# Conv inputs as whole fp32 products with stationary weights, and the conv gate, the three gates and the conv output in split form, in an eight-core diffusion block

## The chip, the cores and the metric

The kernel runs on the eight cores of one Trainium2 chip. Each core computes 128 of the 1024 tokens (16 grid rows of 8 columns) and needs keys and values of all 1280 tokens. The cores exchange nothing. The metric is the device time of the slowest core in microseconds (us). TensorE (PE), VectorE (DVE), ScalarE (ACT), GpSimd (POOL) and the DMA queue of SyncE (SP) each run their own list in order and meet at semaphores.

## The reference, cut to what matters

```python
h = rms_norm(x, norm_mix_pre) * (1 + mod1) + mod0          # x: 1024 tokens, 1024 channels
p = h @ w_in                                                # cx | cb | cc | q | k | v | g | ga | gb
y_conv = (p_cb * conv_rows(p_cc * p_cx, conv_w, conv_b)) @ w_conv_out   # 3 taps along the 64 columns
o = retention(q, k, v) forwards + backwards                 # 4 heads, every token and 256 of context
y_ret = (silu(p_g) * rms_norm(o)) @ w_ret_out
merged = sigmoid(p_ga) * y_conv + sigmoid(p_gb) * y_ret
x = x + mod2 * rms_norm(merged @ w_o, norm_mix_post)
x = x + mod5 * rms_norm(conv_ffn(rms_norm(x) * ...), norm_ffn_post)     # w_up, taps along rows, w_down
```

`mod` is `silu(c) @ w_ada + b_ada`. Everything is fp32. At the edge of a core's 8 columns the row convolution needs the column beside it: 2 x 16 halo tokens per core, whose product `cc * cx` is zero where the grid ends.

## The kernel before

**Blocks.** Every weight matrix comes in blocks of 128 x 1024 fp32 (512 KB). `STAGES` (line 66) numbers those that a product reads: `ka` 4 and `kb` 4 (keys), `q` 8, `cx` 16 (conv inputs cx and cc), `cb` 8 (conv gate), `ga` 8, `co` 8 (conv output), `gb` 8, `g` 16, then `xn` (tokens), `v`, `ro`, `wo`, `up`, `dn`. `RAW` (line 87) is the order of all loads, with the blocks of `w_ada` between them: `ADA_AFTER` puts 12 behind kb1, 2 behind kb2, 6 behind kb3, 4 among cx8 to cx11, and 8 among `gb`. SP issues them in this order (line 472), each into the buffer that `HOME` names; before it, SP waits for whoever used that buffer last. There are six `raw` buffers, and `LATE_SLOTS` more that join later (`JOINS`).

**Two forms of a product.** In split form ACT rounds a block to `w_hi` (line 557), DVE subtracts for `w_lo` (line 987), and PE makes three fast products (`product`, lines 1452 to 1454). There are four pairs of w_hi and w_lo (`SLOT`): a block is rounded when PE is done with the block four split ones earlier (`BEFORE`). In whole form (`NATIVE`, line 103) PE reads the fp32 block as it landed and makes one slow product (line 1472), with no work for ACT and DVE. Before, `q` is whole, and every fourth block of cb, ga, co, gb, g, v and up.

**Conv inputs.** A split block of `cx` is a moving operand of 512 channels against stationary own tokens (`hz_hi`, `hz_lo`); `halo_product` (line 1620) adds two products of 512 columns for the halo tokens. Results stand with tokens on partitions. DVE multiplies them to `p_n` and `ph_n`, PE transposes these (line 1483, events "p" and "ph" of `AFTER`), ACT copies them to `p_t` and applies the centre tap (`cv_y`), DVE the side taps (`conv_taps`).

**Keys and scores.** A key block makes two or three jobs (`keys`). `scores(h)` (line 1560) is 20 products of kbuf and q_t in three chunks of 8, 8 and 4 (`CHUNKS`), in two PSUM banks in turn: the third chunk waits (`sc_ev`) until `decay_scores(h)` on DVE (line 1147) has read the first. `key_modulation` (line 1487) turns eight summed w_ada blocks into columns. `rotate(h, n)` on DVE applies the rotary tables.

```python
            scores(0)
            for j in range(18, 22):
                keys(j)
            scores(1)
            key_modulation(0)
```

Of the kernel before, what the change touches and what calls it, by code (L numbers as in the profile page):

```python
# [102 lines left out]
NATIVE = {U[name] + i for name, count in STAGES if name in ("q", "cb", "ga", "co", "gb", "g", "v", "up") for i in range(count)  # L103
          if name == "q" or i % 4 == 3}
# [3 lines left out]
for _s in range(N_SPLIT):  # L108
    if _s in NATIVE:
        SLOT.append(None)  # L110
        BEFORE.append(-1)
        continue
    _n = _split_before[_s]
    SLOT.append(_n % SLOTS if _s < U["up"] else FFN_RING[(_n - _split_before[U["up"]]) % FFN_SLOTS])
    BEFORE.append(_holder.get(SLOT[_s], -1))
    _holder[SLOT[_s]] = _s
HI_N = [sum(1 for _t in range(_s + 1) if _t not in NATIVE) for _s in range(N_SPLIT)]
for _s in range(N_SPLIT):
# [3 lines left out]
    AHEAD.append(_t)  # L122
# [43 lines left out]
def _tokens(g, *ks):  # L166
# [10 lines left out]
              11: {0: [("shift", 0)], 3: _tokens(4, 0), 4: _tokens(4, 1), 5: _tokens(4, 2), 6: _tokens(4, 3), 7: _tokens(4, 4, 5)},  # L177
              12: {0: _tokens(4, 6), 1: _tokens(4, 7)}}
# [46 lines left out]
def build(nc, io):  # L225
    ps = nc.alloc_psum_tensor("ps", [P, 8, HALF], F32)

    def pair(n):
# [199 lines left out]
    with nc.Block() as block:  # L428
# [3 lines left out]
        def _(sp):  # L432
# [4 lines left out]
            for r, (kind, n) in enumerate(RAW):  # L437
# [100 lines left out]
        def _(act):  # L538
# [53 lines left out]
            def transposed_out(event):  # L592
# [12 lines left out]
                if kind == "p":  # L605
                    for k in range(4):
                        done = act.activation(p_t[:, 4 * b + k, :, 1:OWN_COLS + 1],
                                              bank[:, k * P:(k + 1) * P].rearrange("p (r j) -> p r j", j=OWN_COLS), ACT.Copy)
                    done.then_inc(tp_free[n % 4], 1)
                if kind == "ph":  # L610
                    sides = bank[:, 0:4 * HALO].rearrange("p (k s r) -> p k s r", k=4, s=2)
                    act.activation(p_t[:, tiles, :, 0], sides[:, :, 0, :], ACT.Copy).then_inc(cv_b, 1)
                    act.activation(p_t[:, tiles, :, OWN_COLS + 1], sides[:, :, 1, :], ACT.Copy).then_inc(tp_free[n % 4], 1)

                    freed(act, TP["p", b])
                    freed(act, n)
                    for k in range(4 * b, 4 * b + 4):
                        act.activation(cv_y[:, k, :, :], p_t[:, k, :, 1:OWN_COLS + 1], ACT.Identity,
                                       scale=vec[:, V_CW + KT + k:V_CW + KT + k + 1], bias=vec[:, V_CB + k:V_CB + k + 1]).then_inc(cv_b, 1)
# [116 lines left out]
            act.wait_ge(q_mul, 4)  # L736
            act.wait_ge(d_ok, HEADS)
# [1207 lines left out]
```

## Time and profile before

| | |
|---|---|
| time, median of 3 runs | 579.5 us (578.56 to 580.62) |
| the profiled execution's own time | 579.83 us |
| its span on core 4 (of the eight: 571.2 to 578.0) | 578.0 us |
| busy PE, DVE, ACT, POOL | 93%, 74%, 55%, 18% |
| chain that ended last | PE 53%, DVE 26%, DMA 10%, issue 5%, ACT 4% |
| loads | 136.88 MB, 237 GB/s over the span |

PE is busy nearly throughout, so its rows are read for three things: how long a product of each form takes from start to start, where PE waits, and where its granted clock is low. Matmul rows have modelled ends, hence durations are taken from one start to the next. The DMA line tells in which stretches loads come as fast as they can.

### The profile page before, as it was taken

Reading aid. Unit: us, or ns where it says so; the run is one execution under the profiler, and the core shown is the slowest. Engines: PE = TensorE matmul, PEld = TensorE weight load, DVE = VectorE, ACT = ScalarE, POOL = GpSimd, SP = SyncE. Lnnn points to the kernel's source line nnn. Section 1 sums busy time; section 2 is a strip of 40 time slices with the busy share of each in tenths; the row PEclk is TensorE's granted clock in tenths of the full one; section 3 lists DMA queues with packets and bytes.
Section 4 is the critical chain, followed back from the end, with each engine's and each line's share of the span. In section 5 each row is a group of like instructions: output and inputs, shape, how many; then the busy total and the mean of one; then the engine's idle time right before and its main releaser. Section 6 shows DMA issues by size and latency. Waiting matters only on the chain.

```text
span 578.0 us, 7124 instructions; the slowest of 8 cores (571.2 to 578.0 us)
## 1 busy us (share of the span) xinstructions
PE 534.8 (93%) x2492; PEld 400.7 (69%) x2492; DVE 425.3 (74%) x559; ACT 317.1 (55%) x486; POOL 106.3 (18%) x85
## 2 busy tenths in 40 slices
PE   3988999898999999899988999999899989999985
PEld 0168888857898878577656667886577757777664
DVE  1167962586855798985786546839997988999994
ACT  4177535931212262656545646227587689877772
POOL 1000000000000009930000000009600003666630
PEclk9999998899999999989998999999999999999999
DMA  8997540183873499979999999324899969999900
GB/s 215 261 333 255 181 146 10 64 243 121 235 240 110 147 324 348 329 234 276 328 336 328 322 337 322 115 77 148 255 277 325 344 217 318 325 337 324 326 3 36
DMA packets 37843, 136.88 MB, mean 237 GB/s; under 512 B 4208, under 2 KB 4592, under 8 KB 37680
## 3 DMA queue, kind: packets, MB, share of 16 engines
q1 hardware_dynamic: 37440, 134.59, 72.1%
q0 software_dynamic: 368, 1.84, 1.0%
q8 instruction: 20, 0.33, 0.2%
q14 instruction: 15, 0.12, 0.1%
HBM read 135.89 MB, written 0.52 MB: 236 GB/s over the span
## 4 chain that ended last, share of the span: by engine, by line
PE 53%; DVE 26%; DMA 10%; issue 5%; ACT 4%; DVEq 0%; SPq 0%; ACTq 0%
PE ps L1452 14%; PE ps L1454 13%; PE ps L1453 13%; DVE w_lo L987 13%; DMA raw<-w_ada_a 6%; DMA late<-w_g 4%; PE ps L1560 3%; PE ps L1472 3%; DVE ada_acc L975 2%; DVE u_y L1423 2%; PE ps L1487 2%; DVE u_y L1425 2%; PE ps L1483 2%; ACT w_hi L557 1%; DVE shift_acc L957 1%
## 5 line engine op out<-in xcount | busy, mean ns | idle before, releaser
L987 DVE TENSOR_TENSOR w_lo<-late,w_hi 128x1024 fp32r<-128x1024 f32 x89 | 119.5, 1367 | 22.4 <-ACT w_hi L557 21.2
L557 ACT ACTIVATE w_hi<-late 128x1024 fp32r<-128x1024 f32 x89 | 93.2, 1057 | 56.5 <-PE ps L1454 27.7
L987 DVE TENSOR_TENSOR w_lo<-raw,w_hi 128x1024 fp32r<-128x1024 f32 x62 | 83.4, 1357 | 18.8 <-ACT w_hi L557 18.3
L557 ACT ACTIVATE w_hi<-raw 128x1024 fp32r<-128x1024 f32 x62 | 65.2, 1057 | 31.7 <-PE ps L1454 12.2
L1452 PE MATMUL ps<-w_hi,hz_hi 128*128 128x512 f32 x92 | 41.5, 451 | 5.7 <-DVE w_lo L987 5.6
L510 POOL TENSOR_TENSOR z_lo<-z_sum,z_hi 128x512 fp32r<-128x512 f32 x7 | 11.8, 1716 | 140.5 <-ACT z_hi L812 140.4
L1453 PE MATMUL ps<-w_lo,hz_hi 128*128 128x512 f32 x92 | 37.3, 405 | 0.0
L1454 PE MATMUL ps<-w_hi,hz_lo 128*128 128x512 f32 x92 | 37.2, 404 | 0.0
L1452 PE MATMUL ps<-hx_hi,w_hi 128*128 128x256 f32 (+1 forms) x96 | 33.0, 344 | 1.1 <-DVE hx_lo L1007 1.0
L975 DVE SCALAR_TENSOR_TENSOR ada_acc<-raw,silu_c,ada_acc 128x1024 f32<-128x1024 f32 x24 | 31.2, 1299 | 3.3 <-DVE ada_acc L975 2.6
L1452 PE MATMUL ps<-a_hi,w_hi 128*128 128x512 f32 x80 | 31.7, 396 | 1.0 <-ACT z_sum L809 0.9
L501 POOL TENSOR_TENSOR asum<-a_sc 128x128 f32<-128x128 f32 x8 | 10.8, 1365 | 116.0 <-DVE kbuf L1138 116.0
L1453 PE MATMUL ps<-a_lo,w_hi 128*128 128x512 f32 x80 | 31.6, 395 | 0.0
L1454 PE MATMUL ps<-a_hi,w_lo 128*128 128x512 f32 x80 | 31.6, 395 | 0.0
L1452 PE MATMUL ps<-w_hi,h_hi 128*128 128x512 f32 x66 | 29.9, 453 | 1.5 <-DVE h_lo L1398 1.2
L1453 PE MATMUL ps<-hx_lo,w_hi 128*128 128x256 f32 (+1 forms) x96 | 30.6, 318 | 0.0
L1454 PE MATMUL ps<-hx_hi,w_lo 128*128 128x256 f32 (+1 forms) x96 | 30.6, 318 | 0.0
L1585 PE MATMUL ps<-raw,silu_c 128*2 128x512 f32 x32 | 19.1, 742 | 11.7 <-DMA raw<-w_ada_a 11.7
L532 POOL TENSOR_TENSOR a_raw<-u_y 128x256 f32<-128x256 f32 x11 | 12.7, 1154 | 91.6 <-ACT u_y L905 91.6
L1452 PEld LDWEIGHTS ps<-w_hi,hz_hi 128*128 128x128 f32 x92 | 17.7, 192 | 16.3 <-issue 5.8
L1452 PE MATMUL ps<-hy_hi,w_hi 128*128 128x512 f32 x64 | 26.1, 408 | 0.0
L1454 PE MATMUL ps<-w_hi,h_lo 128*128 128x512 f32 x66 | 25.8, 391 | 0.0
(284 smaller groups left out, 1326.7 us busy)
## 6 DMA issues: line engine op xcount, KB each, us to landing
late<-w_up SPq DMA_DIRECT2D x29, 512.0 KB, 9.5
raw<-w_ada_b SPq DMA_DIRECT2D x28, 512.0 KB, 7.1
raw<-w_ada_a SPq DMA_DIRECT2D x16, 512.0 KB, 12.1
raw<-w_up SPq DMA_DIRECT2D x15, 512.0 KB, 9.4
late<-w_dn SPq DMA_DIRECT2D x15, 512.0 KB, 9.0
tok<-tokens SPq DMA_DIRECT2D x10, 512.0 KB, 12.3
late<-w_v SPq DMA_DIRECT2D x10, 512.0 KB, 18.4
late<-w_ro SPq DMA_DIRECT2D x10, 512.0 KB, 4.8
```

The costliest lines, as they stand in the source:

```text
L510: pool.tensor_tensor(z_lo[:, d, :], z_sum[:, d, :], z_hi[:, d, :].bitcast(F32), ALU.subtract).then_inc(z_lo_ok_p, 1)
L532: pool.tensor_tensor(a_raw[b % 2][:, :, :], u1, u2, ALU.mult).then_inc(up_a, 1)
L557: act.activation(w_hi[SLOT[s]][:, :], raw[HOME[r]][:, :], ACT.Copy).then_inc(hi_done, 1)
L975: done = dve.scalar_tensor_tensor(acc[:, :], src[:, :], silu_c[:, k, 0:1], acc[:, :], ALU.mult, ALU.add)
L987: dve.tensor_tensor(lo[:, :], src[:, :], hi[:, :].bitcast(F32), ALU.subtract).then_inc(raw_used, 1)
L1423: done = dve.scalar_tensor_tensor(y[:, OWN_COLS:P], u[:, 0:P - OWN_COLS], w, y[:, OWN_COLS:P], ALU.mult, ALU.add)
L1452: pe.matmul(out, ah, bh, start=first, stop=False)
L1453: pe.matmul(out, ah, bl, start=False, stop=False)
L1454: return pe.matmul(out, al, bh, start=False, stop=last)
L1472: done = pe.matmul(ps[:, banks + r, :], full, raw[HOME[n]][:, r * HALF:(r + 1) * HALF], start=first, stop=last)
L1560: done = pe.matmul(ps[:, 6 + n % 2, j * P:(j + 1) * P], kbuf[:, 2 * (h % 2) + m, t * P:(t + 1) * P], q_t[:, 2 * h + m, :], start=(m == 0), ...
L1585: done = pe.matmul(ps[0:2, b, :], silu_c[:, k, :], raw[HOME[k]][:, b * HALF:(b + 1) * HALF], start=(k == 0), stop=(k == KT - 1))
```

## The change

Blocks of `cx` become whole: the fp32 block is now stationary, in tiles of 128 channels, and 160 tokens (128 own and 32 halo, `h_own`) move. Eight such products per block leave channels on partitions, so the transposes "p" and "ph", `halo_product` and the small DVE and ACT steps around them go away; `p_t` is written directly. The mask of the halo columns is made early (`mask_b`, `mask_row`) and multiplied into `h_own`. The whole blocks of cb, ga, co, gb and g (12 of them) become split. The first four blocks of `cx` are loaded early, into the space of the pairs 2 and 3 (so kb uses only pairs 0 and 1). The w_ada blocks move forward: 16 behind kb1, 8 behind kb3, 8 in pairs behind cx1, cx3, cx5, cx7. Events of the last token group start one job earlier, `decay_arguments` of all heads stand together, the rotation of head 1 stands behind the query's, and `key_modulation(1)` ahead of the last key jobs.

```diff
-for _n, _count in ((1, 12), (2, 2), (3, 6)):
+for _n, _count in ((1, 16), (3, 8)):
     ADA_AFTER[U["kb"] + _n] = _count
-for _n in range(8):
-    ADA_AFTER[U["gb"] + _n] = 1
-    if _n < 4:
-        ADA_AFTER[U["cx"] + 8 + _n] = 1
+for _n in range(4):
+    ADA_AFTER[U["cx"] + 2 * _n + 1] = 2
+
+EARLY = tuple(U["cx"] + _n for _n in range(4))
...
-NATIVE = {U[name] + i for name, count in STAGES if name in ("q", "cb", "ga", "co", "gb", "g", "v", "up") for i in range(count)
-          if name == "q" or i % 4 == 3}
+NATIVE = {U[name] + i for name, count in STAGES if name in ("q", "cx", "v", "up") for i in range(count)
+          if name in ("q", "cx") or i % 4 == 3}
...
-JOINS = {U["cx"] + 6 + n: n for n in range(8)}
-JOINS.update({U["cb"] + 6: 8, U["xn"] + 2: 9, U["up"] + 10: 10, U["up"] + 11: 11})
+JOINS = {U["cx"] + 10 + n: n for n in range(8)}
+JOINS.update({U["cb"] + 3: 9, U["cb"] + 6: 8, U["up"] + 10: 10, U["up"] + 11: 11})
...
-              11: {0: [("shift", 0)], 3: _tokens(4, 0), 4: _tokens(4, 1), 5: _tokens(4, 2), 6: _tokens(4, 3), 7: _tokens(4, 4, 5)},
-              12: {0: _tokens(4, 6), 1: _tokens(4, 7)}}
+              10: {3: [("shift", 0)], 5: _tokens(4, 0), 7: _tokens(4, 1)},
+              11: dict(zip(range(6), ([e] for e in _tokens(4, 2, 3, 4, 5, 6, 7))))}
...
-            some_lo(1, 0)
+            some_lo(1, 0, 1, 2)
             shift_through(0)
-            some_lo(1, 1, 2, 3)
+            some_lo(1, 3)
...
             lo_through(U["kb"] + 3)
+            raw_through(RAW_OF[U["kb"] + 3] + 3)
             decay_scores(2)
-            raw_through(RAW_OF[U["cx"]])
-            lo_through(U["cx"] + 2)
+            key_modulation(1)
+            raw_through(RAW_OF[U["kb"] + 3] + 7)
+            job_done(dve, JOB_OF[7, "X"])
+            dve.tensor_tensor(h_own[:, :, :], hz_hi[:, :, 0:P + HALO].bitcast(F32), hz_lo[:, :, 0:P + HALO].bitcast(F32), ALU.add).then_inc(own_ok, 1)
...
                         for r in range(2):
                             k = 2 * i + r
-                            w = weights(s, slice(r * HALF, (r + 1) * HALF))
-                            product(ps[:, 2 - 2 * m, :], own(k), w, k == 0, k == KT - 1)
-                            done = halo_product(3 - 2 * m, k, w)
+                            for t in range(4):
+                                done = pe.matmul(ps[:, 2 - 2 * m + t // 2, t % 2 * 2 * P:t % 2 * 2 * P + P + HALO],
+                                                 raw[HOME[n]][:, r * HALF + t * P:r * HALF + (t + 1) * P], h_own[:, k, :],
+                                                 start=(k == 0 and t % 2 == 0), stop=(k == KT - 1 and t % 2 == 1))
```

On PE, at the start of stage `cx`, these rows stood (one half block: three products of `product`, two for the halo):

```order
802 L1454 MATMUL ps<-w_hi_82,hz_lo 128x512
803 L1623 MATMUL ps<-w_hi_82,halo_hl 64x512
804 L1627 MATMUL ps<-w_lo_86,halo_hl 32x512
805 L1452 MATMUL ps<-w_hi_82,hz_hi 128x512
806 L1453 MATMUL ps<-w_lo_86,hz_hi 128x512
```

and these stand there now, one row to a block of eight products:

```order
801 L1460 MATMUL ps<-hy_hi,w_lo_88 128x512
802 L1637 MATMUL ps<-h_own,early_190 128x160 x8
803 L1637 MATMUL ps<-h_own,early_191 128x160 x8
804 L1637 MATMUL ps<-h_own,early_192 128x160 x8
805 L1637 MATMUL ps<-h_own,early_193 128x160 x8
806 L1637 MATMUL ps<-h_own,raw_77 128x160 x8
807 L1637 MATMUL ps<-h_own,raw_78 128x160 x8
```

Ten products of 512 moving columns per block became eight of 160 on fp32.

On DVE, behind the scores of head 0 and ahead of those of head 1 (a_sc is `decay_scores`, ada_acc a w_ada block, w_lo the split of kb2), before:

```order
100 L1147 SCALAR_TENSOR_TENSOR a_sc<-ps,a_sc 128x2x128
101 L1223 TENSOR_SCALAR halo_hl<-hz_lo 128x8x32
102 L973 TENSOR_SCALAR ada_acc_110<-raw_76,silu_c 128x1024
...
113 L975 SCALAR_TENSOR_TENSOR ada_acc_111<-raw_81,silu_c,ada_acc_111 128x1024
114 L987 TENSOR_TENSOR w_lo_88<-raw_76,w_hi_84 128x1024
115 L1147 SCALAR_TENSOR_TENSOR a_sc<-ps,a_sc 128x4x128 x2
```

and now, with the six operations of one `rotate` (rows 97 to 102) in between:

```order
96 L1145 SCALAR_TENSOR_TENSOR a_sc<-ps,a_sc 128x2x128
97 L1129 TENSOR_TENSOR rot_124<-kbuf,trig_k 128x512
...
103 L971 TENSOR_SCALAR ada_acc_111<-raw_77,silu_c 128x1024
...
118 L973 SCALAR_TENSOR_TENSOR ada_acc_112<-raw_80,silu_c,ada_acc_112 128x1024
119 L985 TENSOR_TENSOR w_lo_87<-raw_81,w_hi_83 128x1024
120 L1145 SCALAR_TENSOR_TENSOR a_sc<-ps,a_sc 128x4x128 x2
```

Between the two a_sc groups 12 w_ada blocks became 16, and half a rotation joined them.

On SP, around the ninth block of `cx`, now (raw_79 first holds a w_ada block, then cx8):

```order
80 L485 DMA raw_79<-w_ada_b 128x1024
81 L485 DMA raw_80<-w_ada_b 128x1024
82 L485 DMA raw_81<-w_cx 128x1024
83 L485 DMA raw_82<-w_cx 128x1024
84 L485 DMA raw_77<-w_ada_b 128x1024
85 L485 DMA raw_78<-w_ada_b 128x1024
86 L485 DMA raw_79<-w_cx 128x1024
87 L485 DMA raw_80<-w_cx 128x1024
88 L485 DMA late_178<-w_cx 128x1024
```

Behind cx8 no w_ada block is left; before, twelve stood behind that place.

## Rows read from the trace of the kernel before

**Rows 1.** The page's 40 slices of 14.45 us: DMA busy tenths, GB/s.

```profile
DMA  8997540183873499979999999324899969999900
GB/s 215 261 333 255 181 146 10 64 243 121 235 240 110 147 324 348 329 234 276 328 336 328 322 337 322 115 77 148 255 277 325 344 217 318 325 337 324 326 3 36
```

**Rows 2.** Stretches: PE, PEld, DVE, ACT, POOL busy us, granted clock, DMA share, GB/s.

```profile
201.70:248.80 47.10, 44.97 (x226) 32.63 (x225) 43.09 (x52) 23.91 (x34) 31.35 (x30) 1.00 1.01 332
...
302.00:333.00 31.00, 28.06 (x106) 19.20 (x105) 18.94 (x23) 19.47 (x19) 0.00 (x0) 0.94 1.00 326
```

**Rows 3.** PE in order of time (start, us, operation): paces of the forms.

```profile
163.19 4.63 PE L1560 MATMUL ps<-q_t,kbuf 128*128 128x128 f32 x40
167.80 1.92 PE L1487 MATMUL ps<-ones_r,ada_acc 128*128 128x1 f32 x16
169.57 0.37 PE L1452 MATMUL ps<-hz_hi,w_hi 128*128 128x258 f32 x1
...
204.00 0.40 PE L1452 MATMUL ps<-w_hi,hz_hi 128*128 128x512 f32 x1
204.23 0.40 PE L1453 MATMUL ps<-w_lo,hz_hi 128*128 128x512 f32 x1
...
263.23 1.88 PE L1472 MATMUL ps<-late,h_own 128*128 128x512 f32 x4
...
265.18 0.39 PE L1453 MATMUL ps<-w_lo,hz_hi 128*128 128x512 f32 x1
```

**Rows 4.** PE in order of time: its waits, and the start of stage xn.

```profile
50.33 0.44 PE L1483 MATMUL ps<-ident,tok 128*128 128x128 f32 x2 [1.45 <-DVE hx_lo L1007]
...
102.38 0.39 PE L1452 MATMUL ps<-hz_hi,w_hi 128*128 128x258 f32 x1 [1.80 <-DVE hz_lo L1010]
...
137.33 1.07 PE L1483 MATMUL ps<-ident,q_tmp 128*128 128x128 f32 x8 [1.14 <-DVE q_tmp L1220]
...
304.82 0.47 PE L1452 MATMUL ps<-w_hi,hz_hi 128*128 128x512 f32 x1 [2.13 <-DVE w_lo L987]
...
333.02 1.88 PE L1679 MATMUL ps<-asum,ones_r 128*128 128x512 f32 x4
335.06 0.47 PE L1452 MATMUL ps<-a_hi,w_hi 128*128 128x512 f32 x1 [0.15 <-issue]
```

**Rows 5.** Stretches of 4 us in which the granted clock (third from the end) is low.

```profile
104.00:108.00 4.00, 4.00 (x23) 4.00 (x22) 4.00 (x5) 3.23 (x8) 0.00 (x0) 0.57 0.00 0
...
305.00:309.00 4.00, 3.86 (x11) 2.58 (x11) 3.08 (x3) 1.09 (x2) 0.00 (x0) 0.60 1.03 339
```

**Rows 6.** DVE in order of time between the scores of heads 0 and 1.

```profile
144.62 0.75 DVE L973 TENSOR_SCALAR ada_acc<-raw,silu_c 128x1024 f32<-128x1024 f32 x1
...
156.14 0.75 DVE L973 TENSOR_SCALAR ada_acc<-raw,silu_c 128x1024 f32<-128x1024 f32 x1 [0.25 <-DVE ada_acc L975]
...
162.51 1.23 DVE L987 TENSOR_TENSOR w_lo<-raw,w_hi 128x1024 fp32r<-128x1024 f32 x1 [1.12 <-ACT w_hi L557]
165.17 0.69 DVE L1147 SCALAR_TENSOR_TENSOR a_sc<-ps,a_sc 128x512 f32<-128x512 f32 x1 [1.43 <-PE ps L1560]
```

**Rows 7.** ACT in order of time: roundings of gb4, g8, g12 and xn0, as they landed.

```profile
289.87 1.06 ACT L557 ACTIVATE w_hi<-late 128x1024 fp32r<-128x1024 f32 x1 [2.22 <-DMA late<-w_gb]
...
315.31 1.06 ACT L557 ACTIVATE w_hi<-raw 128x1024 fp32r<-128x1024 f32 x1 [2.12 <-DMA raw<-w_g]
...
322.77 1.06 ACT L557 ACTIVATE w_hi<-late 128x1024 fp32r<-128x1024 f32 x1 [3.87 <-DMA late<-w_g]
323.85 1.28 ACT L796 ACT_TABLE_LOAD   x1
...
328.48 1.15 ACT L554 ACTIVATE w_hi<-late,rinv 128x1024 fp32r<-128x1024 f32 x1 [0.42 <-DMA late<-tokens]
```

**Rows 8.** DMA issues by line: median us from issue to landing.

```profile
raw<-w_ada_b SPq DMA_DIRECT2D x28, 512.0 KB, 7.1
...
raw<-w_q SPq DMA_DIRECT2D x8, 512.0 KB, 3.6
```

More of the change, by code:

```diff
@@ L134 @@
         _queue.insert(0, RAW_SLOTS + JOINS[_s])
-    HOME.append(_queue.pop(0))
-    _queue.append(HOME[-1])
+    if _kind == "split" and _s in EARLY:
+        HOME.append(RAW_SLOTS + LATE_SLOTS + EARLY.index(_s))
+    else:
+        HOME.append(_queue.pop(0))
+        _queue.append(HOME[-1])
     HELD.append(_was.get(HOME[-1]))
@@ L363, in build @@
         raw.append(sb(f"late{8 + n}", [P, D], at))
+    for n in range(4):
+        raw.append(sb(f"early{n}", [P, D], W_AT + 4 * kb * (2 + n // 2 + SLOTS * (n % 2))))
     def sem(name):
@@ L604, in transposed_out, with centre_taps @@
                     act.activation(dst[:, tiles, :].rearrange("p k t -> p (k t)"), bank, ACT.Copy).then_inc(tp_free[n % 4], 1)
[L605 to L619, printed above, removed]
+            def centre_taps(b):
+                act.wait_ge(p_ok, 2 * b + 2)
+                for k in range(4 * b, 4 * b + 4):
+                    act.activation(cv_y[:, k, :, :], p_t[:, k, :, 1:OWN_COLS + 1], ACT.Identity,
+                                   scale=vec[:, V_CW + KT + k:V_CW + KT + k + 1], bias=vec[:, V_CB + k:V_CB + k + 1]).then_inc(cv_b, 1)
             def step(s):
@@ L1616, in _ @@
             scores(2)
+            key_modulation(1)
             for j in range(26, 28):
                 keys(j)
-            def halo_product(bank, k, w):
-                def both_parts(first, last):
-                    return pe.matmul(ps[0:2 * HALO, bank, :], halo_hl[:, k, :, :].rearrange("p s t -> p (s t)"), w[0], start=first, stop=last)
-                if k == 0:
-                    both_parts(True, False)
-                done = pe.matmul(ps[0:HALO, bank, :], halo_hl[:, k, 0, :], w[1], start=False, stop=False)
-                return both_parts(False, k == KT - 1) if k > 0 else done
-            pe.wait_ge(halo_ok, 2)
+            pe.wait_ge(halo_own, 1)
             for b in range(2):
@@ L1666, in _ @@
             for k in range(KT):
-                wide(U["gb"] + k, own(k), 0, k == 0, k == KT - 1, h_own[:, k, :])
-            for n in range(N_TP - 5, N_TP - 1):
+                wide(U["gb"] + k, own(k), 0, k == 0, k == KT - 1, h_own[:, k, 0:P])
+            for n in range(N_TP - 4, N_TP):
                 freed(pe, n)
@@ L1673, in _ @@
                 for k in range(KT):
-                    wide(U["g"] + 8 * blk + k, own(k), 4 - 2 * blk, k == 0, k == KT - 1, h_own[:, k, :])
-            freed(pe, N_TP - 1)
+                    wide(U["g"] + 8 * blk + k, own(k), 4 - 2 * blk, k == 0, k == KT - 1, h_own[:, k, 0:P])
             pe.wait_ge(as_add, HEADS * (NTOK - 1 + NCTX - 1))
```

161 lines of the change are left out of this document (78 added, 83 removed).

## The prediction

> **What bounds the kernel now.** I read the page's slices first [rows 1]: the DMA share is at 9 in the first slices, low between 130 and 200 us, and high again from 205 us on except around the attention sums. Then a table by stretch [rows 2]. From 201.7 to 248.8 us loads come at 332 GB/s while PE is busy 45 of 47 us: here both run at their rate. From 302 to 333 us loads come at 326 GB/s and PE is idle 2.9 of 31 us. There the loads are the bound: ACT rounds a block when it lands. gb4 was rounded at 289.87 us and xn0 at 328.48 us [rows 7], with 24 loads between them in the queue, so a block takes 38.61 / 24 = 1.61 us. Since 512 KB at 326 GB/s is 524.3 / 326 = 1.61 us, both agree. Elsewhere PE is the bound, with waits of 1.45, 1.80, 1.14 and 2.13 us [rows 4], and with stretches of some 4 us at a mean clock of 0.57 to 0.60 [rows 5]: part of them at 1.2 GHz instead of 2.4 GHz. One such stretch costs 4 x (1 - 0.58) = 1.7 us.
>
> **Paces.** From start to start [rows 3]: a fast product of 512 columns 204.23 - 204.00 = 0.23, with the next ones 0.2325 on average; so a split block (six) 1.395 us. A whole block: it starts at 263.23, and the second product of the block behind it at 265.18, one pace after that block's own start; so it takes 265.18 - 0.2325 - 263.23 = 1.72 us. A score product (fp32, 128 moving) is 4.63 / 20 = 0.232 us with its own stationary tile. Eight column sums take 169.57 - 167.80, 1.8 us.
>
> I now walk through the changed program in the trace's time.
>
> **1. Up to the query.** The two token steps that move ahead of the shift sums are those for which PE waited 1.45 us at 50.33 [rows 4]: -1.45 (at the least 0, if DVE is late next). The last token group's events start one job earlier, six of them spread over job 11, so its split is ready when job 12 wants it. The waits of 1.80 us at 102.38 and of 0.27 us behind it go, and with them I let the low clock at 104 to 108 us go [rows 4, 5]: -2.07 and -1.7 (0 if the clock falls anyway). The query's rotation no longer stands behind that of head 1: the 1.14 us at 137.33 go. Sum -6.4.
>
> **2. A new wait in the scores of head 1.** This is the price. PE needs the first chunk of head 1 read by DVE before it may write the third. Before, DVE had 12 w_ada blocks, the split of kb2 and nothing else in between, and came in time (165.17) [rows 6]. Now 16 w_ada blocks and half a rotation precede the read. Counted with PE's own shift of 1.14 us only: the scores start at 163.19 - 1.14 = 162.05, and 16 of 20 products end at 165.8. DVE is free behind head 0 at 144.62 - 1.14, less the halo copy that goes, 143.3; half a rotation is six operations like the read of 0.69 us, which overlap a little, 3.8 (147.1); eight w_ada blocks take 156.14 - 144.62 = 11.52 us, so 16 take 23.0 (170.1). kb2's load follows the eleventh w_ada block into its buffer (162.6) and lands 7 us later, as w_ada blocks in such a full ring do [rows 8]; rounding and splitting are 1.06 and 1.23 [rows 6, 7], hence 171.9, and the first chunk is read at 172.6. The wait is 172.6 - 165.8 = 6.8 us (5.5 if kb2 lands at once, 8 if every w_ada block takes a load's 1.61 us). Behind it I add one stretch of low clock, 1.7 us (0 to 1.7). What queues behind: the key sums of block 0, then kb2's jobs.
>
> **3. To the start of cx.** `key_modulation(1)` now stands ahead of cx (+1.7, taken from inside it). PE reaches cx at 201.7 - 6.4 + 6.8 + 1.7 + 1.7 = 205.5. DVE makes `h_own` behind the read of head 2, four w_ada blocks at 1.5 us and two adds, some 8.5 us, while PE has `key_modulation(1)` and the last two key jobs, 24 products each at about 0.23 us, some 12.7 us: no wait. The first four blocks of cx have long landed, in the empty queue of 130 to 145 us: nothing.
>
> **4. Stage cx.** Before, 160 fast products, 160 x 0.2325 = 37.2 us. Now 128 products of 160 fp32 columns. No row shows this form. From the score product by columns: 0.232 x 160 / 128 = 0.290, so 37.1 us. From the whole block at 1.72 us for 1024 columns: 160 x 1.72 / 1024 = 0.269, so 34.4. I take 37.1, whose tiles also change with every product. So the stage itself gains nothing; only its transposes behind it go. The ninth block may wait: its buffer is freed by a w_ada block that DVE takes only after the scores of head 3. PE: eight blocks 18.6 and the scores 4.5, so 228.6. DVE: scores start at 205.5 + 13.9 = 219.4, take 4.63 and the last read 0.4 more, then one w_ada block of 1.5: issue at 226.0, landing 3.6 us later [rows 8] at 229.6. Cx8 starts 1 us late, cx ends at 248.2, nearly where it did (248.8).
>
> **5. From cb to the end of g.** PE's work: 48 split blocks x 1.395 = 67.0, two column sums 3.6, transposes of cb 0.8, the last sums 2.04 [rows 4]: 73.4 us, so xn could start at 321.6 instead of 335.06. The twelve converted blocks give 12 x 0.325 = 3.9 of this; two low clocks [rows 5] and the waits are the rest. But each block is a load. Since cx8, the queue has no gap and no w_ada block: before, twelve stood behind that place, 12 x 1.61 = 19 us of loads. From cx8's landing, 55 loads to g15 at 1.61 are 88.6 us: 318.2. Rounding, splitting, the block and the sums add 1.06 + 1.23 + 1.4 + 2.0 = 5.7: 323.9. So the loads still end last, 2.3 us behind PE's own work. DVE has 48 x 1.23 = 59 and some 9 us of conv and gate steps, under 71. ACT's two table loads (1.28) with their function (1.06, as a rounding, 2.3 together) [rows 7] exceed by 0.7 us what the four pairs give as slack (3 x 1.395 - 1.06 - 1.23 - 0.3 = 1.6): +1.4, not hidden in my count. xn at 325.4.
>
> **6. Behind the start of xn** ten token blocks with 24 products each let the queue catch up in both kernels, as the GB/s fall to 77 [rows 1]; the rest is unchanged, 578.0 - 335.06 = 242.9.
>
> **Sum.** 335.06 - 325.4 = 9.7 us less; the profiled execution took 579.83, 1.8 over its span and 0.3 over the median of 579.5. 579.5 - 9.5, rounded, is 570 us.
>
> **A rule of the Trainium skill** bears on step 5. The rows show 326 GB/s in the loaded stretch, with all cores loading. The Trainium skill (HBM Reference, Specifications (TRN2)) gives about 358 GB/s effective per core. By that a block would take 1.46 us, an estimate from that page, 55 of them 80.5, and the loads would end before PE. The trace's own rate decides here, and the case "loads not last" below needs nothing from the page.
>
> **The rivals.**
> *Loads not last, clock not lost.* Loads at the 1.56 us of the better slices (337 GB/s) [rows 1], and no fall of the clock behind the wait of step 2: PE alone counts, 321.6 - 1.7 + 1.4 = 321.3, or 13.7 us less: 566. For it: the 1.14 us wait at 137 us is followed by no stretch of low clock. Against: 6.8 us is far longer, and waits of 2 us are followed by one [rows 4, 5].
> *ACT and DVE become the bound where all is split.* Each of the some 17 side steps of ACT and DVE in that stretch (0.7 to 1.3 us like those of rows 6 and 7, some 18 us) delays a block once slack is used up. If half of it shows, 9 - 2.3 = 6.7 less 1.4 counted: 575. Against: DVE is busy only 19 of 31 us where every fourth block is whole [rows 2].
> *No gain that can be told.* The wait of step 2 at 8, a low clock behind both column sums in cb (3.4), half of the token gains lost (2.6): some 7 to 8 back: 578.
> *Slower: the loads stay behind.* All 55 loads hang on when cx8 is issued and on their pace. From g8 to g12 four loads took 322.77 - 315.31 = 7.46, or 1.87 each [rows 7]. At that pace 55 take 102.8 instead of 88.6: 584. It decides from 1.61 + 11.2 / 55 = 1.81 us a load on. Against: the mean over 24 loads is 1.61.
> *Slower: the stationary tile isn't hidden.* Each fp32 product shows as two passes, so there are 256, each with another tile. Were each to stand behind a load as long as a whole pass of the scores, 4.63 / 40 = 0.116 us, 256 x 0.116 = 30 us more: 600. Against: those forty passes hold their own tile loads within the 0.116 [rows 3], which scaled to 160 columns is what step 4 counts. The Trainium skill (TensorE: Matmul & The Clock Gate, The mechanism) says that a weight load overlaps a running matmul only where its row group differs; by this rule it would happen, and these rows speak against it.
>
> **Chances.** The forecast 0.50, loads not last 0.18, ACT and DVE bound 0.14, no gain 0.07, loads behind 0.09, tiles not hidden 0.02. What can be told from no change is 0.3%, 577.8 to 581.2. Faster by more: 0.50 + 0.18 + 0.14 + 0.01 = 0.83; within: 0.06; slower: 0.11. The likeliest case itself spans 567 to 573 (bounds of steps 1, 2 and 4). The range reaches to the case of 566 with 3 us for the lighter bound of step 4, and up to the case of no gain: 563 to 579.
>
> **What would show it.** Right: a PE wait of 6 to 7 us in the scores of head 1 on DVE's a_sc, no wait near 50 and 102 us; cx at 2.3 us a block; loads at over 320 GB/s from cx8 to g15 without a gap; xn starting near 325. Wrong: cx slower than 2.5 us a block, PE waits on w_lo in cb, ga and co, or cx8 landing after 235.

## The result, and the profile after

The changed kernel took 577.55 us (median of seven runs, 576.25 to 579.04) beside 580.7 for the kernel before on the same chip: a ratio of 0.9937, 95% interval 0.9917 to 0.9957, or 3.7 us less (the two medians differ by 3.1). The forecast was 9.5 us less (570). Executions in which some cores ran at a lower clock throughout are left out here and below, and where the traced one was such (e8_filled70), only the cores that kept their clock are read. The profiled execution took 576.51 us, its span is 574.5 us on core 0 (568.9 to 574.5 over the eight).

Where the time went, by the start of four stages on PE. The means are over the eight cores' records, in brackets stands the core that was profiled as the slowest (core 4 before, core 0 after):

| stretch, us | before | after | forecast |
|---|---|---|---|
| start to scores of head 0 | 137.7 (139.34) | 131.9 (130.99) | 132.9 |
| scores of head 0 to those of head 1 | 24.8 (23.85) | 23.9 (23.86) | 23.9 |
| scores of head 1 to cx | 38.5 (38.50) | 53.0 (53.29) | 48.7 |
| cx to xn | 130.8 (133.37) | 120.4 (122.32) | 119.9 |
| xn to the end | (242.9) | (244.0) | 242.9 |

The third row holds most of the miss. This is PE of the changed kernel in order of time (start, us, operation); the first three rows answer to those of the scores in [rows 3]:

```profile
154.85 3.73 PE L1556 MATMUL ps<-q_t,kbuf 128*128 128x128 f32 x32
166.69 2.08 PE L1556 MATMUL ps<-q_t,kbuf 128*128 128x128 f32 x8 [8.11 <-DVE a_sc L1145]
168.56 3.41 PE L1493 MATMUL ps<-ones_r,ada_acc 128*128 128x1 f32 x16
...
208.14 8.85 PE L1637 MATMUL ps<-h_own,early 128*128 128x160 f32 x64
216.83 4.51 PE L1637 MATMUL ps<-h_own,raw 128*128 128x160 f32 x32
221.18 4.63 PE L1556 MATMUL ps<-q_t,kbuf 128*128 128x128 f32 x40
226.69 4.61 PE L1637 MATMUL ps<-h_own,raw 128*128 128x160 f32 x32 [0.88 <-DMA raw<-w_cx]
233.77 2.65 PE L1637 MATMUL ps<-h_own,raw 128*128 128x160 f32 x12 [2.47 <-DMA raw<-w_cx]
...
300.55 0.50 PE L1458 MATMUL ps<-w_hi,hz_hi 128*128 128x512 f32 x1 [1.28 <-DVE w_lo L985]
...
321.37 0.50 PE L1458 MATMUL ps<-w_hi,hz_hi 128*128 128x512 f32 x1 [1.46 <-DVE w_lo L985]
328.44 1.88 PE L1666 MATMUL ps<-asum,ones_r 128*128 128x512 f32 x4
```

The wait in the scores of head 1 is there, 8.11 us on this core and 7.0 to 8.4 on the others. What follows it is slower than before: the column sums take 3.41 us where they took 1.92 [rows 3]. The waits of 0.88 and 2.47 us in cx are for loads. xn starts at 330.46, two us behind the last row; before it was 335.06 [rows 4].

The same stretch as a table of windows (PE, PEld, DVE, ACT, POOL busy us, then granted clock, DMA share, GB/s):

```profile
162.00:166.00 4.00, 0.00 (x0) 0.00 (x0) 2.00 (x3) 1.78 (x3) 0.00 (x0) 0.63 0.97 310
166.00:170.00 4.00, 3.31 (x16) 3.31 (x16) 1.66 (x4) 0.00 (x0) 0.00 (x0) 0.50 1.03 360
170.00:174.00 4.00, 4.00 (x20) 4.00 (x20) 1.65 (x4) 0.00 (x0) 0.00 (x0) 0.50 0.24 79
174.00:178.00 4.00, 4.00 (x21) 3.82 (x21) 3.87 (x7) 0.45 (x2) 0.00 (x0) 0.67 0.00 0
...
302.00:330.00 28.00, 26.00 (x107) 19.49 (x106) 23.44 (x27) 22.36 (x22) 0.00 (x0) 1.00 1.00 328
```

The clock falls to 1.2 GHz while PE is idle (0.63 from 162 to 166 us, 0.50 behind it) and stays there for some 10 us of work. The wait thus costs 8.1 and then about 5 us more, against 1.7 us in the forecast. DVE in that place, which answers to [rows 6]:

```profile
139.68 0.75 DVE L971 TENSOR_SCALAR ada_acc<-raw,silu_c 128x1024 f32<-128x1024 f32 x1
...
161.53 1.28 DVE L973 SCALAR_TENSOR_TENSOR ada_acc<-raw,silu_c,ada_acc 128x1024 f32<-128x1024 f32 x1 [0.21 <-DVE ada_acc L973]
164.81 1.22 DVE L985 TENSOR_TENSOR w_lo<-raw,w_hi 128x1024 fp32r<-128x1024 f32 x1 [2.00 <-ACT w_hi L570]
165.96 1.28 DVE L1145 SCALAR_TENSOR_TENSOR a_sc<-ps,a_sc 128x512 f32<-128x512 f32 x2
```

ACT in the same place, the rounding of kb2 as it landed:

```profile
163.73 1.06 ACT L570 ACTIVATE w_hi<-raw 128x1024 fp32r<-128x1024 f32 x1 [13.43 <-DMA raw<-w_k]
```

SP's issue of kb2 and kb3:

```profile
155.40 1.83 SPq L485 DMA_DIRECT2D raw<-w_k  x2
```

Sixteen w_ada blocks run from 139.68 to 162.8. Then DVE waits 2 us for kb2's rounding and only then reads the scores. Kb2 was issued at 155.40 and rounded as it landed, at 163.73.

In cx the order of DVE, and behind it that of SP's DMA issues, show why the ninth block is late:

```profile
225.84 0.42 DVE L1145 SCALAR_TENSOR_TENSOR a_sc<-ps,a_sc 128x256 f32<-128x256 f32 x1 [0.20 <-PE ps L1556]
226.18 1.28 DVE L973 SCALAR_TENSOR_TENSOR ada_acc<-raw,silu_c,ada_acc 128x1024 f32<-128x1024 f32 x1
```

SP:

```profile
217.49 1.83 SPq L485 DMA_DIRECT2D raw<-w_ada_b  x2
220.49 1.83 SPq L485 DMA_DIRECT2D raw<-w_cx  x2
222.36 0.91 SPq L485 DMA_DIRECT2D raw<-w_ada_b  x2
227.55 2.26 SPq L485 DMA_DIRECT2D raw<-w_cx  x2
```

Cx8 is issued at 227.55, when the w_ada block in its buffer is done, and lands at 233.77, 6.2 us later, behind four blocks issued since 220.49. The forecast had 226.0 plus 3.6 us. The page shows the idle queue ahead of this (slices of 14.36 us; the 13th has 3 GB/s, the 14th to 16th some 180):

```profile
PEclk9999999999968999899999999999999989999999
...
GB/s 248 304 298 255 184 110 74 94 318 144 291 289 3 163 166 209 327 335 340 313 334 341 315 337 294 113 110 144 276 285 340 341 171 305 339 333 332 314 7 37
```

From cx8 the queue runs full. Block g15, the last ahead of the tokens, is rounded at 324.15 (ACT in order of time):

```profile
324.15 1.06 ACT L570 ACTIVATE w_hi<-late 128x1024 fp32r<-128x1024 f32 x1 [0.61 <-DMA late<-w_g]
```

So 55 loads took 324.15 - 233.77 = 90.4 us or 1.64 each, where 1.61 was forecast.

### The profile page after: what moved, and what is told of

Its sections match the earlier page's. It is cut to its first block, busy times and chain, and to the rows that moved or that the text cites. A ratio compares the mean times of both kernels' runs of the same rounds, so it can differ in the third digit from the quotient of the medians.

```text
span 574.5 us, 7285 instructions; the slowest of 8 cores (568.9 to 574.5 us)
## 1 busy us (share of the span) xinstructions
PE 527.8 (92%) x2598; PEld 416.9 (73%) x2598; DVE 415.6 (72%) x553; ACT 307.8 (54%) x465; POOL 94.8 (17%) x85
## 3 DMA queue, kind: packets, MB, share of 16 engines
q0 software_dynamic: 368, 1.84, 0.9%
## 4 chain that ended last, share of the span: by engine, by line
PE 53%; DVE 24%; DMA 14%; ACT 4%; issue 4%; DVEq 0%; SPq 0%; ACTq 0%
DVE w_lo L985 13%; PE ps L1458 12%; PE ps L1460 12%; PE ps L1459 12%; PE ps L1637 6%; DMA raw<-w_ada_a 4%; DMA late<-w_gb 4%; DMA late<-w_g 3%; PE ps L1556 3%; PE ps L1478 2%; DVE ada_acc L973 2%; PE ps L1493 2%; DVE u_y L1429 2%; ACT w_hi L570 2%; DVE u_y L1431 2%
## 5 line engine op out<-in xcount | busy, mean ns | idle before, releaser
L985 DVE TENSOR_TENSOR w_lo<-late,w_hi 128x1024 fp32r<-128x1024 f32 x92 | 124.0, 1376 | 35.3 <-ACT w_hi L570 35.0
L570 ACT ACTIVATE w_hi<-late 128x1024 fp32r<-128x1024 f32 x92 | 96.1, 1057 | 61.7 <-DMA late<-w_cb 30.5
L985 DVE TENSOR_TENSOR w_lo<-raw,w_hi 128x1024 fp32r<-128x1024 f32 x55 | 73.0, 1341 | 13.2 <-ACT w_hi L570 13.0
L570 ACT ACTIVATE w_hi<-raw 128x1024 fp32r<-128x1024 f32 x55 | 57.9, 1058 | 38.4 <-DMA raw<-w_k 27.7
L973 DVE SCALAR_TENSOR_TENSOR ada_acc<-raw,silu_c,ada_acc 128x1024 f32<-128x1024 f32 x28 | 36.0, 1286 | 6.2 <-DVE ada_acc L973 5.1
L1458 PE MATMUL ps<-w_hi,hz_hi 128*128 128x512 f32 x80 | 32.3, 404 | 3.3 <-DVE w_lo L985 3.2
L1459 PE MATMUL ps<-w_lo,hz_hi 128*128 128x512 f32 x80 | 31.5, 394 | 0.0
L1460 PE MATMUL ps<-w_hi,hz_lo 128*128 128x512 f32 x80 | 31.5, 393 | 0.0
L1556 PE MATMUL ps<-q_t,kbuf 128*128 128x128 f32 x160 | 19.8, 284 | 9.0 <-DVE a_sc L1145 8.1
L1459 PE MATMUL ps<-w_lo,h_hi 128*128 128x512 f32 x66 | 26.3, 398 | 0.0
```

What stands on the lines that cost most here:

```text
L570: act.activation(w_hi[SLOT[s]][:, :], raw[HOME[r]][:, :], ACT.Copy).then_inc(hi_done, 1)
L973: done = dve.scalar_tensor_tensor(acc[:, :], src[:, :], silu_c[:, k, 0:1], acc[:, :], ALU.mult, ALU.add)
L985: dve.tensor_tensor(lo[:, :], src[:, :], hi[:, :].bitcast(F32), ALU.subtract).then_inc(raw_used, 1)
L1458: pe.matmul(out, ah, bh, start=first, stop=False)
L1459: pe.matmul(out, ah, bl, start=False, stop=False)
L1460: return pe.matmul(out, al, bh, start=False, stop=last)
```

## The experiments

My theory behind the result: the missing 6 us are a wait in head 1 with a much longer stretch of half clock behind it, and a late ninth block of cx. Rivals: the clock falls for another reason; PE's own work or rounding and splitting, not loads, set the end of g. The runs below were timed beside the kernel before at 582 to 583 us (580.7 above), so ratios and not times are compared. Each ratio is to the kernel before on the same chip, and a difference in us is a difference of ratios times 580.7.

**e1_ada12: 12 w_ada blocks ahead of kb2 instead of 16.**

```diff
-for _n, _count in ((1, 16), (3, 8)):
+for _n, _count in ((1, 12), (2, 4), (3, 8)):
...
             key_modulation(0)
+            raw_through(RAW_OF[U["kb"] + 2] + 4)
```

> The changed kernel with 12 w_ada blocks ahead of kb2 again and 4 between kb2 and kb3 (taken by DVE behind key_modulation(0)), 8 behind kb3 as changed. Theory: the 8.1 us wait in the scores of head 1 and the 13 us of half clock behind it come from the 16 w_ada blocks ahead of the split of kb2. By the rows of the changed kernel DVE then ends twelve blocks at 158.3, splits kb2 to 159.5 and reads the first chunk at 159.5, where PE waits since 158.6: a wait of about 1 us, no half clock, Z of kb2 near 163.4 instead of 171.8, cx near 200 instead of 208.1, xn some 8 us earlier, time 568 to 569. Rival A (the clock falls anyway, or the wait moves on to kb3): only the wait's own size less a new one, -4, 572 to 573. Rival B (loads alone set the end of g and are not moved by this): cx starts earlier and waits for its ninth block, below 1 us of gain, 576.

Measured: ratio 0.9782 (0.9719 to 0.9845), runs at 569.3 and 570.5. Mean from these scores to cx 43.7 us instead of 53.0. The wait fell to 3.14 us on the profiled core and to 0.2 to 1.1 on the others (PE in order of time):

```profile
164.29 1.16 PE L1557 MATMUL ps<-q_t,kbuf 128*128 128x128 f32 x8 [3.14 <-DVE a_sc L1145]
165.29 2.86 PE L1494 MATMUL ps<-ones_r,ada_acc 128*128 128x1 f32 x16
```

DVE there:

```profile
162.41 1.23 DVE L985 TENSOR_TENSOR w_lo<-raw,w_hi 128x1024 fp32r<-128x1024 f32 x1 [2.86 <-ACT w_hi L570]
163.56 1.28 DVE L1145 SCALAR_TENSOR_TENSOR a_sc<-ps,a_sc 128x512 f32<-128x512 f32 x2
```

ACT there:

```profile
161.32 1.06 ACT L570 ACTIVATE w_hi<-raw 128x1024 fp32r<-128x1024 f32 x1 [8.47 <-DMA raw<-w_k]
```

Four blocks on the wrong side of kb2 were worth 9.3 us on the mean: 7.0 of wait (7.9 to 0.9); the remaining 2.3 go with the clock, as far as e8_filled70 below bears that out. What remains of the wait on this core is kb2's landing, not DVE's work. The ratio, from only two runs, is 9.0 us below the changed kernel's, and even the upper end of its interval is 5.3 below it. Rival B (1 us) falls, and so does A (4 to 5 us), except that on this core the clock fell again behind its 3.14 us (column sums of 2.86 us).

**e2_filled and e8_filled70: PE makes 58, or 70, unread products while it waits.**

```diff
                     n = USE_OF["sum", h, c]
+                    if h == 1 and c == 2:
+                        pe.wait_ge(key_ev, 17)
+                        for _ in range(58):
+                            pe.matmul(ps[:, 0, 0:2 * P], hz_hi[:, 0, 0:P], hz_hi[:, 1, 0:2 * P], start=True, stop=True)
```

> The changed kernel with 58 products that nobody reads (128 x 256, some 6.5 us) on PE just ahead of the third chunk of head 1, where PE waits 8.1 us. The wait for DVE stays as long. Theory: the idle time itself makes the granted clock fall to half, and this costs 5 us behind the wait (chunk 2.1 instead of 0.9, column sums 3.4 instead of 1.9, Z of kb2 5.3 instead of 3.1): all of it goes, cx starts near 203, time near 571.5. Rival (as forecast, a low clock costs 1.7 us whatever the length of the wait, or it falls for another reason): -1.7 to 0, 575 to 576.5.

> e2_filled with 70 products instead of 58 (8.4 us), so that PE is not idle at all ahead of the last chunk of head 1; in e2_filled 1.19 us of idle time were left and half clock still followed, from 171.7 to 178. Theory (idle time just ahead of the column sums makes the granted clock fall, even 1.2 us of it): no half clock, the stretch from the start of these scores to cx is 53.3 - 4.8 = 48.5 us instead of 53.3, time 571.5 to 572.5. Rival (the chunk and the column sums alone bring it, idle or not): as e2_filled, 51.8 us and 575 to 576.

Measured with 58: ratio 0.9898 (0.9851 to 0.9944), 2.3 us below the changed kernel where 5 or more were expected; the filling was too short. On the profiled core 1.19 us of idle time was left (PE):

```profile
169.33 1.16 PE L1560 MATMUL ps<-q_t,kbuf 128*128 128x128 f32 x8 [1.19 <-DVE a_sc L1145]
```

The clock fell later and for a shorter time (0.69 from 170 to 174 us, 0.50 from 174 to 178). The mean from the scores to cx was 50.4, so 2.6 of the clock's cost went. With 70, the windows of core 0, whose clock was 0.986 over the execution (columns as above):

```profile
170.00:174.00 4.00, 4.00 (x35) 4.00 (x36) 2.42 (x5) 0.00 (x0) 0.00 (x0) 1.00 0.63 236
174.00:178.00 4.00, 4.00 (x20) 3.29 (x19) 3.87 (x7) 0.45 (x2) 0.00 (x0) 1.00 0.01 2
```

PE of the same core:

```profile
168.36 1.16 PE L1560 MATMUL ps<-q_t,kbuf 128*128 128x128 f32 x8
169.36 1.84 PE L1493 MATMUL ps<-ones_r,ada_acc 128*128 128x1 f32 x16
...
231.03 5.17 PE L1641 MATMUL ps<-h_own,raw 128*128 128x160 f32 x24 [3.33 <-DMA raw<-w_cx]
```

The clock never falls in this stretch, the column sums take 1.84 us again, and from the scores to cx it is 48.9 us on the mean of cores 0 and 1, 0.4 from what was expected. The wait for DVE is as long as in the changed kernel; only the idle time is gone. So 53.0 - 48.9 = 4.1 us are the price of the clock alone. The Trainium skill (TensorE: Matmul & The Clock Gate, Why this matters for your kernels) warns of idle gaps between bursts of matmuls; the trace agrees. The time fell by about as much: ratio 0.9874 (0.9827 to 0.9922), 3.7 us below the changed kernel, that is 573.4 beside 580.7, where 571.5 to 572.5 were expected. PE reached cx earlier and waited 3.33 us for its loads instead of 2.47.

**e4_dve_cx: DVE takes the w_ada blocks of cx earlier.**

```diff
-                    elif n >= 4:
-                        raw_through(RAW_OF[U["cx"] + n])
+                    elif n == 0:
+                        raw_through(RAW_OF[U["cx"] + 4])
+                    elif n == 5:
+                        raw_through(RAW_OF[U["cx"] + 6])
+                    elif n == 6:
+                        raw_through(RAW_OF[U["cx"] + 8])
```

> The changed kernel with DVE's order in stage cx changed: w_ada blocks 24 to 27 ahead of the rotation of head 3, 28 and 29 ahead of the scores of head 3, 30 and 31 behind them ahead of the products to p_t. Theory: cx6 and cx8 land late since their buffers are freed by w_ada blocks that DVE takes late (28 at 226.2 behind the scores). Now block 28 is read at about 221, so cx8 is issued 5 to 6 us earlier; the waits of 0.88 and 2.47 us in cx and the half clock behind the second go (5 us), the loads to g15 start 5 us earlier, xn near 325.5, time near 571.5. Rival (the load queue is full by then, transfers not issues are late): gain below 1 us, 576. Rival (the rotation of head 3 comes late for its scores and PE waits there instead): slower, 578.

Measured: ratio 0.9849 (0.9803 to 0.9895), 5.1 us below the changed kernel. PE in order of time has no wait left in cx:

```profile
211.65 8.85 PE L1641 MATMUL ps<-h_own,early 128*128 128x160 f32 x64
...
224.69 4.63 PE L1560 MATMUL ps<-q_t,kbuf 128*128 128x128 f32 x40
229.15 8.86 PE L1641 MATMUL ps<-h_own,raw 128*128 128x160 f32 x64
```

SP's issue of cx8 and cx9:

```profile
225.25 1.57 SPq L485 DMA_DIRECT2D raw<-w_cx  x2
```

Cx8 goes out 13.6 us behind the start of cx instead of 19.4, and cx to xn takes 115.8 us on the mean instead of 120.4. The order of DVE, not the rate of the queue, made the loads late. The 5.1 us are about what was expected (571.5), and both rivals fall.

**e9_half_loads: 13 us of loads less, and nothing else.** The right half of each block of co and gb is not loaded, so the output is not the reference's.

```diff
+                if kind == "split" and STAGE_OF[n][0] in ("co", "gb"):
+                    sp.dma_start(raw[HOME[r]][:, 0:HALF], src[:, 0:HALF]).then_inc(raw_in[HOME[r]], 16)
...
```

> The changed kernel, but of each block of co and gb only the left half is loaded; the right half is what the buffer held, so the output isn't the reference's. 16 x 0.8 = 13 us of loads are left out between cx and xn, all else is issued as before. Theory (from cx8 to g15 the loads end last, PE's own work 3 us ahead of them): PE's waits of 1.28, 0.44 and 1.46 us in g go, xn starts some 3 us earlier relative to the start of cx (119 instead of 122.3 us), time 573. Rival (the waits for w_lo in g come from ACT and DVE, as each block is rounded and split): nothing changes, 576 to 577.

Measured: the waits of 1.28 and 1.46 us are gone, 0.21 to 0.44 is left (PE in order of time):

```profile
309.05 0.47 PE L1461 MATMUL ps<-w_hi,hz_hi 128*128 128x512 f32 x1 [0.44 <-DVE w_lo L988]
324.79 0.50 PE L1461 MATMUL ps<-w_hi,hz_hi 128*128 128x512 f32 x1 [0.21 <-DVE w_lo L988]
```

From cx to xn the profiled core took 119.35 us instead of 122.32, as expected, but it is another core (7, not 0); the mean of the cores fell only from 120.4 to 119.4, and the ratio is 0.9917 (0.9887 to 0.9947), 1.2 us less than the changed kernel and inside the uncertainty, where 573, or 4 us less, was expected. These waits were for loads; on most cores PE's own work ended only about 1 us ahead of them.

**e3_whole and e10_before_split: the twelve converted blocks, undone in the one kernel and done alone in the other.** In e3_whole the list in `NATIVE` gets cb, ga, co, gb and g back; in e10_before_split it loses them:

```diff
-NATIVE = {U[name] + i for name, count in STAGES if name in ("q", "cb", "ga", "co", "gb", "g", "v", "up") for i in range(count)
+NATIVE = {U[name] + i for name, count in STAGES if name in ("q", "v", "up") for i in range(count)
```

> The changed kernel with the twelve blocks (every fourth of cb, ga, co, gb, g) whole again, nothing else undone. Theory (from cx8 on the loads end last, 55 at 1.64 us): PE's 3.9 us more work lies inside its waits for loads, and the last block needs no rounding and no split, so xn starts between 1 us earlier and 1 us later than 330.5: 575.5 to 577.5. Rival (PE's own work ends last in cb to g): +3.9, 580.4. Rival (rounding and splitting are what holds PE): faster by 2 us or more, 574 or less.

> The kernel before with one part of the change alone: the twelve whole blocks of cb, ga, co, gb and g are split, cx stays split as it was, the w_ada blocks stay where they were. PE has 12 x 0.325 = 3.9 us less work. Theory (the loads end last in g there too, so this part gives nothing by itself): the stretch from the end of cx to xn stays within 1 us of 86.3, time 579 to 580.5, ratio 0.998 to 1.001. Rival (PE's work ends last there): -3.9, 576, ratio 0.993. Rival (DVE and ACT, with twelve blocks more beside w_ada in gb, become the bound): slower, 582, ratio 1.004.

Measured: e10_before_split 0.9991 (0.9967 to 1.0014): nothing, and cx to xn 130.3 against 130.8 on the mean. With 3.9 us less work PE waits more often in gb, where w_ada blocks share the queue with the weights: between cx and xn 9.1 us on the mean of the cores, where the kernel before has 5.8 (PE of e10_before_split):

```profile
299.61 0.50 PE L1452 MATMUL ps<-w_hi,hz_hi 128*128 128x512 f32 x1 [0.92 <-DVE w_lo L987]
...
...
311.10 0.77 PE L1452 MATMUL ps<-w_hi,hz_hi 128*128 128x512 f32 x1 [2.14 <-DVE w_lo L987]
```

e3_whole: ratio 0.9961 (0.9935 to 0.9987), 1.4 us slower than the changed kernel, which the intervals do not tell from nothing; but cx to xn is 2.4 us longer on the mean (122.8), and each of the eight cores (122.3 to 123.6) is at or above the longest of the changed kernel's (122.3). I had expected -1 to +1 there, so that missed: of the 3.9 us of PE's work, 2.4 show. The conversion gives nothing where w_ada blocks load in gb, and 2.4 us once they have moved out.

**e7_events: the token events put back.** `JOB_EVENTS` of jobs 10 and 11, the two token steps and the calls on DVE as in the kernel before.

> The changed kernel with the events of the last token group (and the shift sums) back at jobs 11 and 12 and the two token steps back behind the first shift block. Theory as forecast: PE again waits 1.45 us near 50 and 1.8 us ahead of job 12, with low clock behind it, so scores of head 0 start 5 us later: +5, but the wait for DVE in head 1, whose w_ada blocks start behind the scores of head 0, stays: 581 to 582. Rival (the column sums of the shift make the clock fall in any place, so only the waits count): +2 to +3, 579.

Measured: 580.98 and 581.87, by the means 0.998 of the kernel before on that chip; scores of head 0 start at 135.1 on the mean instead of 131.9. That is 3.2 us later, and 1.9 to 3.1 later than in the other versions, which all share the changed kernel's first stretch (132.0 to 133.2): nearer to the rival's 2 to 3 than to my 5. The wait near 50 us is back, the one ahead of job 12 only in part (PE, two places):

```profile
50.89 0.44 PE L1489 MATMUL ps<-ident,tok 128*128 128x128 f32 x2 [1.50 <-DVE hx_lo L1005]
...
101.90 0.39 PE L1458 MATMUL ps<-hz_hi,w_hi 128*128 128x258 f32 x1 [0.76 <-DVE hz_lo L1008]
```

No low clock followed this wait of 0.76 us.

**e11_cols128: the price of the new form.** `h_own[:, k, :]` becomes `h_own[:, k, 0:P]`.

> The changed kernel with only the 128 own tokens moving in the products of cx; the halo columns aren't computed, so the output isn't the reference's. It prices the new form: 160 columns took 0.271 us from start to start (six blocks in 13.04 us with eight products each). Theory (the moving columns alone set the pace): 0.217 us, 1.74 us a block. Rival (the change of the stationary tile sets a floor, as in the scores with 0.232 for 128 columns): 0.232 us, 1.86 us a block. The time of the whole is not the question, some 5 us less at the most.

The halo columns are not computed, so the output is not the reference's. Measured, 579.24 in one run; PE in order of time:

```profile
212.29 7.30 PE L1637 MATMUL ps<-h_own,early 128*128 128x128 f32 x64
...
223.01 1.17 PE L1556 MATMUL ps<-q_t,kbuf 128*128 128x128 f32 x9
```

Six blocks in 223.01 - 212.29 = 10.72 us are 0.223 us a product, against 0.272 with 160 columns (221.18 - 208.14 over 48). So 32 columns cost 0.048, and 0.03 us of a product does not go with the columns. The value is between the two expected, nearer to the columns'. The whole took no less: 0.9935 of the kernel before on that chip, in one run, beside 0.9937 with all columns.

**e5_both and e6_read_first: the causes removed together.** e5_both joins e1_ada12 and e4_dve_cx. e6_read_first adds this:

```diff
-            lo_through(U["kb"] + 2)
+            raw_through(RAW_OF[U["kb"] + 2] - 1)
             decay_scores(1)
+            lo_through(U["kb"] + 2)
```

> The w_ada order of e1_ada12 and the DVE order in cx of e4_dve_cx together. In e1_ada12 PE still waited 2.51 us for cx8; in e4_dve_cx the stretch from cx to xn fell from 122.3 to 116.4 us. Theory (both causes are real and lie behind one another): cx starts near 204, xn 116.5 later near 321, 4 us less than e1_ada12: 566 to 567. Rival (both edits buy the same time, since the load queue is one chain): no less than e1_ada12, 570.

> e5_both, and DVE reads the scores of head 1 ahead of the split of kb2 instead of behind it. In e1_ada12 DVE was free at 159.6 and idle 2.9 us for kb2's rounding (landed at 161.3) before it read, and PE waited 3.1 us and then had half clock from 166 to 173. Theory: the wait in the scores goes, PE makes the last chunk and the column sums by 164 and finds kb2's split ready at about 163.7: 4.3 us less, and up to 2 us more if the clock holds, 561 to 563. Rival (the idle time and the half clock move on to the first job of kb2, whose landing is the bound): 565 to 566.

Measured: e5_both 0.9711 (0.9673 to 0.975), 565.0 to 567.1; e6_read_first 0.9682 (0.9653 to 0.9712), 563.2 to 565.7. The gains add: e5_both is 13.1 us below the changed kernel, where its two parts alone gave 9.0 and 5.1. In e6_read_first no core waits in the scores of head 1, and the scores are back at their pace (PE in order of time, then the windows):

```profile
158.70 4.79 PE L1562 MATMUL ps<-q_t,kbuf 128*128 128x128 f32 x40
163.32 1.91 PE L1499 MATMUL ps<-ones_r,ada_acc 128*128 128x1 f32 x16
```

Windows of the same kernel:

```profile
162.00:166.00 4.00, 3.89 (x33) 3.75 (x33) 3.03 (x6) 1.55 (x3) 0.00 (x0) 0.97 0.99 353
166.00:170.00 4.00, 4.00 (x22) 3.99 (x22) 3.51 (x3) 0.00 (x0) 0.00 (x0) 0.60 1.00 316
```

A short fall of the clock behind the column sums stays (0.60 from 166 to 170 us), hence 1.5 us on the mean (42.4 from the scores to cx against 43.9), not the 4 to 6 expected: in e5_both the wait was already down to 0.3 to 1.8 us. This version is 2.6% faster than the changed kernel and 3.2% faster than the one before.

## Why the prediction was wrong

The direction was right, and so were the places of the long waits and what PE waits for there; the size was not. Of the 6.2 us by which the span was under-estimated (574.5 against 568.3), by steps:

- **Step 1** (up to the query) forecast -6.4; the profiled cores differ by 8.35 at the scores of head 0, the means by 5.8. Undoing the token events alone cost 2 to 3 of that (e7_events); the rest, the query's rotation among it, was not undone alone. The wait near 102 us is gone, of the one near 50 us 0.38 is left on the profiled core. The sum was about right; that the profiled core came out 1.9 us better than forecast is the choice of core, as the mean came out 0.6 worse.
- **Step 2** (the wait in head 1) is the step that failed, by size. The wait came at 8.1 on the profiled core against 6.8 (range 5.5 to 8), since kb2 was rounded 8.9 us behind the start of these scores (163.73 - 154.85), where I had 7.6 (162.6 + 7 - 162.05). Its issue came 0.55 us behind that start, exactly as forecast, and DVE ended its sixteen blocks at 8.0, as forecast too; the load took 8.3 us where I had 7. "Behind it I add one stretch of low clock, 1.7 us (0 to 1.7)" was the worse term: on the profiled core it was some 5 us, on the mean 4.1 (e8_filled70). I took the price from stretches behind waits of 2 us [rows 4, 5] and used it for a wait four times as long, and treated it as an upper bound, though no row showed the clock behind a long wait. From scores of head 1 to cx this is 53.3 against 48.7: 4.6 us of the 6.2.
- **Step 3** held apart from that: no wait for `h_own`, and `key_modulation(1)` took 1.8 us.
- **Step 4**: the products ran at 0.272 us, the lower of my two bounds (0.269), not at 0.290. That gave 2.3 us back. But the terms for the ninth block failed: it landed at 233.8 instead of 229.6, because cx began 2.6 us later, and since I took 3.6 us from issue to landing, the median of the w_q loads in a queue that was nearly empty [rows 8]. Here four blocks had been issued in the 7 us ahead of it and it took 6.2. Waits of 0.88 and 2.47 and some 1.8 us of half clock behind them stand where one us was forecast. Cb started 44.7 us behind cx, not 42.7.
- **Step 5** held in sum: 77.7 us from cb to xn against 77.2. The pace of 1.61 us a block measured 1.64, and the loads did end last, by some 3 us on the profiled core and 1 on the mean (e9_half_loads). No low clock is left in that stretch on any core. The Trainium skill (HBM Reference, Specifications (TRN2)) gives about 358 GB/s a core; the window from 302 to 330 us of the changed kernel shows 328, so 1.46 us a block was not reached. The gain of the conversion rests on the move of the w_ada blocks (e10_before_split, e3_whole).
- **Step 6**: 244.0 against 242.9. The mean granted clock from 454 to 476 us is 0.92 on this core and 1.00 on core 4 before; on other cores of both kernels it is 0.92 too. This 1.1 us is not the change's.

One more thing was in the base: I worked from the slowest core, whose stretch from cx to xn was 133.4 us where the eight cores had 130.8. A part of what I removed there, 2.5 us, was that core's bad luck in that run, and the slowest core of another run has its own. The two low clocks of [rows 5] in that stretch, 3.4 us on core 4, cost 1.1 us on the mean, and nothing on four of the cores.

Of the rivals, the tile loads behind 256 passes did not come: by the rule of the Trainium skill (TensorE: Matmul & The Clock Gate, The mechanism), a weight load overlaps only where its row group differs, and 30 us would have been added; the 0.272 us a product says otherwise. The same section also has PE pull a load for the background weight buffer ahead of running products, and with that the 0.272 agrees. "ACT and DVE become the bound" came at one place, the start of ga: behind eight side steps of DVE (2.39 us from 264.30) a split was late on core 5 (PE):

```profile
267.87 0.50 PE L1458 MATMUL ps<-w_hi,hz_hi 128*128 128x512 f32 x1 [1.62 <-DVE w_lo L985]
```

On core 3 the wait there was 1.02 us, and on the profiled core none. "No gain that can be told" (578) was nearest in size, but by luck: of its three terms only the wait of step 2 at 8 came. Neither column sum in cb had a low clock behind it, and 5.8 of the 6.4 us of step 1 were there on the mean.

## What to carry to other kernels

A new wait on the busy engine costs its length plus what the granted clock takes behind it: here 8 us of idle time cost 4 to 5 more, where stretches behind 2 us had shown 1.7. Before moving work ahead on an engine, look at which short operation that another engine waits for is queued behind it; here, four w_ada blocks behind that read instead of ahead of it were worth 9.3 us on the mean, and converting twelve blocks 2.4. And the landing time of a load is to be taken from a place where the queue is as full as it will be there.

## What was not expected of the hardware

The granted clock fell with 8.1 us of idle time, it fell with 1.2 us of idle time ahead of the last chunk and the column sums (e2_filled), and it did not fall when that gap was closed (e8_filled70). It also fell with no wait at all, behind the column sums in e6_read_first (0.60), and did not at the same place in the kernel before (1.00 from 166 to 174 us). What tells these last two apart stays open. In fp32 with a stationary tile that changes with every product, 128 columns took 0.223 us and 160 took 0.272, so all but some 0.03 us of a product goes with the columns, and the tile change is nearly hidden.
